# First modulation read by column blocks, five projections as their inputs arrive, the convolution ahead of the second modulation

### What is the reference?

```python
cond = jax.nn.silu(c)
mod = cond @ w_mod[l] + b_mod[l]                       # 1024 -> 6 * 1024
shift1, scale1, gate1, shift2, scale2, gate2 = jnp.split(mod, 6, axis=-1)
h = _modulate(_rmsnorm(x, norm1_g[l]), shift1, scale1) # h * (1 + scale) + shift
proj = h @ w_in[l]                                     # 1024 -> 2048
y_conv = conformer_conv(proj[..., 0:512], ...)         # GLU, causal depthwise conv of width 31, norm, swish
y_attn = moba_attention(q, k, v, rel_bias)             # from proj[..., 512:1280]
y_pool = multiscale_pool(proj[..., 1280:1536], ...)
y_sgu = spatial_gating(proj[..., 1536:2048], ...)
mixed = _rmsnorm(concatenate([y_conv, y_attn, y_pool, y_sgu]), mix_out_g)
x = x + gate1 * (mixed @ w_out[l])
h = _modulate(_rmsnorm(x, norm2_g[l]), shift2, scale2)
x = x + gate2 * moe_ffn(h, ...)                        # top 4 of 32 experts
return _rmsnorm(x, final_norm_g)
```

### What does the change do?

`w_mod`'s first two parts are read in four column blocks of 256 columns (all 1024 rows of both parts in two loads), into the slots of `w2_slots`, alternating with the loads of `w_in`, which no longer wait for the modulation. Each block is summed by VectorE on its own (8 operations on 512 elements), its four column sums are taken by TensorE between the row chunks, and its two row chunks are scaled and multiplied next. The small loads are issued from ScalarE's queue; x is first in SyncE's queue, in four parts. Five products instead of four take the chunks as they arrive, 16 instead of 12 products (BASE) are finished ahead of attention, and each step of attention carries two matmuls, in its first eight steps. VectorE does the convolution before part B of the second modulation.

```diff
-        acc0 = view(48, 2048)
+        acc0 = view(56, 2048).rearrange("p (c g n) -> p c g n", c=4, g=2)
...
+        wmod_c = a["w_mod"].rearrange("l (r p) (g n) -> p (l r) g n", p=P, g=6)
...
-        BASE = 12
-        TURN = (0, 1, 6, 7)
+        BASE = 16
+        WIDE = 5
+        MISC = 7
+        BANKS = (2, 3, 4, 5, 6, 0, 1, 7, 2, 3)
         def proj_bank(i):
-            return ps[:, 2 + i % 4 if i < BASE else 4 + i % 2, :]
+            return ps[:, BANKS[i] if i < len(BANKS) else 4 + i % 2, :]
+        def evacuated(i):
+            return sum(kind != "a" for kind, _, _ in PROJ[:i + 1])
...
-            sp.dma_start(cst[:], consts_d).then_inc(l_cst, 16)
-            for r, name in ((R_C, "c"), (R_N1, "norm1_g"), (R_N2, "norm2_g"), (R_MIX, "mix_out_g"), (R_CB, "conv_b")):
-                n = a[name].shape[1] // P
-                sp.dma_start(parms[r:r + n, :], a[name].rearrange("l (r q) -> (l r) q", q=P)).then_inc(l_par, 16)
-            sp.dma_start(parms[R_BMOD:R_BMOD + 48, :], a["b_mod"].rearrange("l (r q) -> (l r) q", q=P)).then_inc(l_par, 16)
-            sp.dma_start(taps_r[:], a["conv_w"].rearrange("l t (h q) -> (l t h) q", q=P)).then_inc(l_par, 16)
-            sp.dma_start(sgub_r[:], a["sgu_b"].rearrange("l h q -> (l h) q")).then_inc(l_par, 16)
-            sp.dma_start(relb[0:NBUCK, :], a["rel_bias"]).then_inc(l_par, 16)
-            sp.dma_start(relb[NBUCK:NBUCK + 1, :], consts_d[0:1, C_ONES:C_ONES + NH]).then_inc(l_par, 16)
-            sp.dma_start(buckets, buckets_d).then_inc(l_par, 16)
-            sp.dma_start(sguw_r, a["sgu_w"].rearrange("l h i j -> i (l h) j")).then_inc(l_par, 16)
-            for k in range(KC):
-                sp.dma_start(w1_slots[:, k, :].rearrange("p (g n) -> p g n", g=2), wmod_r[k][:, 0:2, :]).then_inc(l_w1[k], 16)
-                if k == 1:
-                    sp.dma_start(x_sb, x_rows).then_inc(l_x, 16)
-            for k in range(KC):
-                sp.wait_ge(s["v_mod0"], k + 1)
-                sp.dma_start(w1_slots[:, k, :], win_r[k]).then_inc(l_w1[k], 16)
+            for t in range(NT):
+                sp.dma_start(x_sb[:, t, :], x_rows[:, t, :]).then_inc(l_xt[t], 16)
+            for c in range(4):
+                if c >= 2:
+                    sp.wait_ge(s["v_mod0"], KC * (c - 1))
+                for g in range(2):
+                    sp.dma_start(w2_slots[:, 2 * (c % 2) + g, :].rearrange("p (r n) -> p r n", r=KC),
+                                 wmod_c[:, :, g, 256 * c:256 * c + 256]).then_inc(l_wm[c], 16)
+                for k in (2 * c, 2 * c + 1):
+                    sp.dma_start(w1_slots[:, k, :], win_r[k]).then_inc(l_w1[k], 32)
             for i in range(2 * KC):
-                if i >= 4:
+                if i < 4:
+                    sp.wait_ge(s["v_mod0"], KC * (3 + i // 2))
+                else:
                     sp.wait_ge(s["v_modB"], i - 3)
                 dst = w2_slots[:, i % 4, :].rearrange("p (g n) -> p g n", g=2)
...
-            pool.wait_ge(s["e_act"], BASE)
+            pool.wait_ge(s["e_act"], evacuated(13))
...
+            act.dma_start(cst[:], consts_d).then_inc(l_cst, 16)
+            for r, name in ((R_C, "c"), (R_N1, "norm1_g"), (R_N2, "norm2_g"), (R_MIX, "mix_out_g"), (R_CB, "conv_b")):
+                n = a[name].shape[1] // P
+                act.dma_start(parms[r:r + n, :], a[name].rearrange("l (r q) -> (l r) q", q=P)).then_inc(l_par, 16)
...
+            act.dma_start(sguw_r, a["sgu_w"].rearrange("l h i j -> i (l h) j")).then_inc(l_par, 16)
...
-            act.wait_ge(l_x, 16)
-            for t in range(NT):
+            for t in range(NT):
+                act.wait_ge(l_xt[t], 16)
                 nc.scalar.activation(rows[:, t, :], x_sb[:, t, :], ACT.Square, accum_out=st[:, t:t + 1]).then_inc(s["a_ss"], 1)
...
-            act.wait_ge(s["c_mod"], 1)
             for k in range(KC):
+                act.wait_ge(s["c_mod"], k // 2 + 1)
                 act.wait_ge(s["t_hT"], k + 1)
-                nc.scalar.activation(colsT[:, k, :], ps[:, TURN[k % 4], :], ACT.Identity, bias=mod[:, k:k + 1],
+                nc.scalar.activation(colsT[:, k, :], ps[:, k % 2, :], ACT.Identity, bias=mod[:, k:k + 1],
                                      scale=gs1[:, k:k + 1]).then_inc(s["a_hT"], 1)
...
-                    if (KC * j + KC - 1) // 4 == i:
+                    if (KC * j + KC - 1) // 2 == i:
...
-            for k in range(KC):
-                dve.wait_ge(l_w1[k], 16)
-                if k == 0:
-                    V.tensor_scalar(acc0, w1_slots[:, 0, :], cond[:, 0:1], None, ALU.mult).then_inc(s["v_mod0"], 1)
-                else:
-                    dve.wait_ge(s["v_mod0"], k)
-                    V.scalar_tensor_tensor(acc0, w1_slots[:, k, :], cond[:, k:k + 1], acc0, ALU.mult, ALU.add).then_inc(s["v_mod0"], 1)
-                if k == 3:
-                    dve.wait_ge(s["a_sd"], 1)
-                    link(V.reciprocal(st[:, 8:12], st[:, 4:8]))
-                    for t in range(NT):
-                        V.tensor_scalar(rows[:, t, :], x_sb[:, t, :], st[:, 8 + t:9 + t], None, ALU.mult).then_inc(s["v_xn"], 1)
-            dve.wait_ge(s["m_mod0"], 1)
-            link(V.tensor_tensor(mod[:, 0:16], ps[:, 2, 0:16], pc[:, R_BMOD:R_BMOD + 16], ALU.add))
-            V.scalar_tensor_tensor(gs1[:], mod[:, 8:16], 1.0, pc[:, R_N1:R_N1 + KC], ALU.add, ALU.mult).then_inc(s["c_mod"], 1)
             dve.wait_ge(s["t_wmix"], 1)
             V.tensor_tensor(wmixT, ps[:, 5, :].rearrange("p (h i) -> p h i", h=NH),
                             cst[:, None, C_TRI:C_TRI + P].to_broadcast([P, NH, P]), ALU.mult).then_inc(s["c_wmix"], 1)
-            dve.wait_ge(s["m_mod0"], 1)
+            dve.wait_ge(s["a_sd"], 1)
+            link(V.reciprocal(st[:, 8:12], st[:, 4:8]))
+            for t in range(NT):
+                V.tensor_scalar(rows[:, t, :], x_sb[:, t, :], st[:, 8 + t:9 + t], None, ALU.mult).then_inc(s["v_xn"], 1)
             link(V.memset(ypad[:, :, 0:PADT], 0.0))
+            cols1 = mod[:, 0:16].rearrange("p (g k) -> p g k", g=2)
+            bias1 = pc[:, R_BMOD:R_BMOD + 16].rearrange("p (g k) -> p g k", g=2)
+            sums1 = ps[:, MISC, 0:16].rearrange("p (g k) -> p g k", g=2)
+            for c in range(4):
+                dve.wait_ge(l_wm[c], 32)
+                for r in range(KC):
+                    w = w2_slots[:, 2 * (c % 2):2 * (c % 2) + 2, 256 * r:256 * r + 256]
+                    if r == 0:
+                        V.tensor_scalar(acc0[:, c, :, :], w, cond[:, 0:1], None, ALU.mult).then_inc(s["v_mod0"], 1)
+                    else:
+                        dve.wait_ge(s["v_mod0"], KC * c + r)
+                        V.scalar_tensor_tensor(acc0[:, c, :, :], w, cond[:, r:r + 1], acc0[:, c, :, :],
+                                               ALU.mult, ALU.add).then_inc(s["v_mod0"], 1)
+                dve.wait_ge(s["m_mod0"], c + 1)
+                k2 = slice(2 * c, 2 * c + 2)
+                link(V.tensor_tensor(cols1[:, :, k2], sums1[:, :, k2], bias1[:, :, k2], ALU.add))
+                V.scalar_tensor_tensor(gs1[:, k2], cols1[:, 1, k2], 1.0, pc[:, R_N1 + 2 * c:R_N1 + 2 * c + 2],
+                                       ALU.add, ALU.mult).then_inc(s["c_mod"], 1)
...
-            for c in range(KC):
-                mod_chunk(c)
             for c in range(2):
                 dve.wait_ge(s["p_proj"], 2 * c + 2)
...
+            for c in range(KC):
+                mod_chunk(c)
             dve.wait_ge(s["m_modA"], 1)
...
-                if k >= 4:
-                    pe.wait_ge(s["a_hT"], k - 3)
-                turn(TURN[k % 4], k, rows, None, s["t_hT"])
-            for k in range(4):
+                if k >= 2:
+                    pe.wait_ge(s["a_hT"], k - 1)
+                turn(k % 2, k, rows, None, s["t_hT"])
+            def column_sums1(c):
+                pe.wait_ge(s["v_mod0"], KC * (c + 1))
+                if c:
+                    pe.wait_ge(s["c_mod"], c)
+                for g in range(2):
+                    for j in range(2):
+                        at = 8 * g + 2 * c + j
+                        last = T.matmul(ps[:, MISC, at:at + 1], acc0[:, c, g, P * j:P * j + P], ones[:, 0:1], start=True, stop=True)
+                last.then_inc(s["m_mod0"], 1)
+            for k in range(2):
                 turn_x(k)
-            pe.wait_ge(s["v_mod0"], KC)
-            column_sums(2, acc0, s["m_mod0"])
...
                 if k == 0:
-                    j = i - 4 if i < BASE else i - 2
-                    if i == 0:
-                        pe.wait_ge(s["c_mod"], 1)
                     if i == 3:
                         pe.wait_ge(s["c_wmix"], 1)
-                    if j in (1, 3):
-                        pe.wait_ge(s["e_glu"], j // 2 + 1)
-                    elif j in (0, 2):
-                        pe.wait_ge(s["e_act"], j // 2 + 1)
-                    elif j >= 4:
-                        pe.wait_ge(s["e_act"], j - 1)
+                    if i == 7:
```

(40 more changed lines are left out.)

### What did one profiled run look like?

One profiled execution on the slowest core, in us unless ns is written; L12 is line 12 of the kernel. 1 busy time (PEld: TensorE's weight loads), 2 busy tenths in 40 slices (PEclk: granted clock), 3 DMA queues, 4 the chain that ended last, 5 costly groups with the idle time before them and its releaser, 6 DMA issues.

```text
span 1648.3 us, 22559 instructions
## 1 busy us (share of the span) xinstructions
PE 1524.2 (92%) x6943; PEld 1211.3 (73%) x6944; DVE 1404.3 (85%) x1145; ACT 1029.4 (62%) x833; POOL 202.6 (12%) x137
## 2 busy tenths in 40 slices
PE   1899999468999999999999999999999999999992
PEld 1555577457888888888888888888888888888871
DVE  4498766648999899999999999999999999999987
ACT  1113744236777777777777777777777777777761
POOL 1001542101010000000010000000100000001014
PEclk9998979579999999999999999999999999999996
DMA  9924330755888884778888888889888883888864
GB/s 336 418 109 132 149 106 39 282 222 217 364 362 361 364 360 202 310 323 347 357 360 354 362 359 360 334 336 373 363 361 371 367 368 152 323 364 355 331 248 192
DMA packets 80050, 494.21 MB, mean 300 GB/s; under 512 B 13714, under 2 KB 14454, under 8 KB 26172
## 3 DMA queue, kind: packets, MB, share of 16 engines
q1 hardware_dynamic: 48908, 331.15, 49.1%
q10 hardware_dynamic: 19008, 138.42, 20.9%
q0 software_dynamic: 12112, 24.37, 4.2%
HBM read 489.15 MB, written 25.44 MB: 312 GB/s over the span
## 4 chain that ended last, share of the span: by engine, by line
PE 83%; DVE 9%; DMA 5%; issue 1%; ACT 1%; SPq 1%; DVEq 0%; ACTq 0%; POOLq 0%
PE ps L1531 30%; PE ps L1560 23%; PE ps L1534 15%; DMA w_slots<-in_w_mod 3%; DVE arena L857 2%; PE ps L1507 2%; PE ps L1514 2%; PE ps L1525 2%; PE ps L1284 2%; DMA arena<-h_scratch,cur_tok 2%; PE ps L1406 2%; PE ps L1497 2%; PE ps L1287 1%; PE ps L1550 1%; DVE arena L816 1%
## 5 line engine op out<-in xcount | busy, mean ns | idle before, releaser
L713 ACT ACTIVATE w_ring<-w_slots 128x2048 fp32r<-128x2048 f32 x272 | 521.6, 1919 | 259.1 <-PE ps L1534 168.6
L1095 DVE TENSOR_TENSOR w_ring<-w_slots,w_ring 128x2048 fp32r<-128x2048 f32 x272 | 616.5, 2287 | 75.3 <-ACT w_ring L713 71.1
L1531 PE MATMUL ps<-w_ring,xT 128*128 128x512 f32 x2176 | 554.2, 397 | 0.0
L1531 PEld LDWEIGHTS ps<-w_ring,xT 128*128 128x128 f32 x2176 | 405.0, 189 | 85.2 <-issue 0.3
L1560 PE MATMUL ps<-w_ring,aT 128*128 128x512 f32 x1632 | 383.5, 394 | 0.0
L1560 PEld LDWEIGHTS ps<-w_ring,aT 128*128 128x128 f32 x1632 | 307.0, 188 | 67.2 <-DVE w_ring L1101 0.4
L1101 DVE TENSOR_TENSOR w_ring<-w_slots,w_ring 128x2048 fp32r<-128x2048 f32 x136 | 308.2, 2287 | 25.5 <-ACT w_ring L717 25.5
L717 ACT ACTIVATE w_ring<-w_slots 128x2048 fp32r<-128x2048 f32 x136 | 261.1, 1922 | 62.8 <-PE ps L1534 53.7
L1534 PE MATMUL ps<-w_ring,xT 128*128 128x512 f32 x1088 | 292.0, 390 | 0.0
L1534 PEld LDWEIGHTS ps<-w_ring,xT 128*128 128x128 f32 x1088 | 204.2, 188 | 44.2 <-DVE w_ring L1095 0.5
L477 POOL DMA_INDIRECT ys_scratch<-arena,cur_out x33 | 63.5, 1925 | 901.8 <-ACT arena L708 901.8
(11 more groups left out here) (254 smaller groups left out, 1231.3 us busy)
## 6 DMA issues: line engine op xcount, KB each, us to landing
w_slots<-in_exp_w SPq DMA_DIRECT2D x260, 1024.0 KB, 10.0
w_slots<-in_exp_w ACTq DMA_DIRECT2D x132, 1024.0 KB, 7.1
w_slots<-in_w_mod SPq DMA_DIRECT2D x16, 1024.0 KB, 18.6
w_slots<-in_w_in SPq DMA_DIRECT2D x8, 1024.0 KB, 20.9
w_slots<-in_w_mod SPq DMA_DIRECT2D x16, 512.0 KB, 5.2
w_slots<-ys_scratch SPq DMA_DIRECT2D x4, 2048.0 KB, 11.5
w_slots<-in_w_out SPq DMA_DIRECT2D x4, 1024.0 KB, 4.8
arena<-in_x SPq DMA_DIRECT2D x1, 2048.0 KB, 14.6
```

What stands on the lines that cost most here:

```text
L713: nc.scalar.activation(w_ring[:, (k + off) % NRING, HI, :], w1_slots[:, k, :], ACT.Copy).then_inc(h_w1, 1)
L1095: V.tensor_tensor(w_ring[:, r, LO, :], w1_slots[:, k, :], w_ring[:, r, HI, :].bitcast(F32), ALU.subtract).then_inc(d_w1, 1)
L1531: T.matmul(ps[:, n, :], xT[:, x, k, :], w_ring[:, r, HI, 512 * n:512 * n + 512], start=False, stop=False)
```

### How long did it take before?

| what | value |
|---|---|
| median of 3 runs | 1650.4 us |
| the profiled execution's own time | 1650.13 us |
| its span in the profile | 1648.3 us |
| mean granted TensorE clock | 0.964 of full speed |
| TensorE (PE) busy | 1524.2 us, 92% |
| VectorE (DVE) busy | 1404.3 us, 85% |
| ScalarE (ACT) busy | 1029.4 us, 62% |
| GpSimd (POOL) busy | 202.6 us, 12% |
| HBM read, written | 489.15 MB, 25.44 MB |

### Did it help?

New time over old: 1.0139, so slower.

The changed kernel takes 1672.35 us (median of 4 runs, 1672.22 to 1675.15), the kernel before 1650.64 us beside it: 21.7 us slower, a ratio of 1.0139 with a 95% interval of 1.0127 to 1.0152 (the ratios here and below are not quotients of the two medians, which would be 1.0132).

A forecast was written before the change was run, and what follows sets the result against it. TensorE was taken to bound the kernel around the change, before attention and in its first twelve rounds. Terms: -15.5 + 27.5 + 7.5 - 10.5 = +9 us, so 1660 us, 1649 to 1671 in 8 of 10 cases.

The forecast's parts named there:

- Main cause: Before attention: four whole projections (32 matmuls) move there from attention's rounds, adding 27.5 us.
- about 49 us with its latencies: Attention's first twelve rounds: fall from 59.7 only to about 49 us, as VectorE has 43.3 us there; 10.5 us saved.
- up to 8 us on the slow side: Attention's rounds: TensorE's granted clock may fall once they are thinner, costing up to 8 us more, outside the sum.
- the start of the first product: Kernel's start: first product near 37 us instead of after 51.6 us, 15.5 us sooner.
- the term for the stops: Before attention: column sums, addition and scaling interrupt TensorE four times, about 3 us each; with two more transposed chunks net 7.5 us.
- gains nothing: Before attention: moving the convolution ahead gains nothing, as VectorE ends at 141 us but TensorE has products until 144.5.
- What follows is unchanged: After attention's first twelve rounds: no change in time, so no term in the sum.

### Why the prediction got the direction right and the size wrong

The forecast was 1660 us, 1649 to 1671; measured were 1672.35 us, 21.7 us above the kernel before instead of 9 us, outside the range.

Main cause, forecast and borne out. The change moves four whole projections (32 matmuls, 27.5 us) out of attention's first twelve rounds (a round is one head-and-chunk step) into the stretch before attention, where TensorE is busy nearly without a gap. Done alone in the kernel before, this costs 15.3 us (ratio 1.0101, 1.0079 to 1.0123): the first attention score is 27.4 us later, and the twelve rounds shrink only from 58.6 to 48.2 us. In the changed kernel they shrink to 49.2 us: 9.3 us given back, where 10.5 us had been forecast. The rounds were full of TensorE's work before (58.55 of 58.55 us busy) and are not after (39.7 of 49.2 us).

The forecast had the rounds at "about 49 us with its latencies", because VectorE has some 43 us of its own there. VectorE's 41.9 busy us are indeed a floor. But of the other 7.3 us part may be TensorE's clock: it fell from 0.97 to 0.78 of full speed in the rounds, TensorE works at about half speed in 16 of the 49.2 us, and 24.0 us of the chain of waits are TensorE's. The forecast had kept that fall outside its sum, as up to 8 us on the slow side. In another trace with the same rounds (VectorE's old order put back) the chain is mostly VectorE's, 29.8 of 47.6 us against TensorE's 10.1, so the two engines' chains lie close together. That the size came out may be in part luck; no run separates the latencies from the clock.

The step that failed most is the start of the first product: "I put that product near 37 us: 15.5 us sooner". It started at 42.9 us, 9.7 us sooner, 5.8 us short. The argument moved the small loads (parameters and constants) to another queue and put any delay of their landing at nothing, without a reason. They had stood ahead of the large loads on one queue and landed by 14.0 us; issued from a second queue beside x and the first weight block they landed at 21.8 us, and the chain of ScalarE and VectorE to the first product hangs on them. With the small loads put back ahead of the large ones the first product started at 35.5 us and the kernel took 1665.7 us, 6.7 us less. The Trainium skill, "DMA: Bandwidth & Descriptors", section "Queues, rings and completion order", says that each DMA engine takes turns between the queues it has work for; by that rule small loads beside large ones on another queue get a share and no precedence, and the traces agree (21.8 against 14.4 us).

The second step that failed is the term for the stops, at which TensorE leaves its products to take column sums of the modulation and waits for the result: "four times for about 3 us each", with two more transposed chunks "net 7.5 us". The first stop lies ahead of the first product. Each of the three others took 2.05 us, sums included, so less than 3 us by itself. What was missing is the clock behind it: after a stop with 1.26 us of pure idle time the granted clock is 0.73 in the next five products, which take 6.25 instead of 4.29 us. So such a stop costs 4.0 us, the three cost 12.0 us, and with 0.9 us for the transposed chunks the stretch grew, beside the 27.5 us, by 12.8 us: 5.3 us more than forecast. Three stops of 3 us and the chunks would have been 9.9 us; how the forecast came down to 7.5 us it does not say. With the column sums issued between running products, the stops and the slow products behind them went together, and the kernel took 1662.2 us, 10.2 us less. The prediction did name the clock as a risk, but only for attention's rounds.

Convolution "gains nothing": right. With VectorE's old order put back alone the time is unchanged (1672.6 us). The reason given, that TensorE ends after VectorE, was right by only 0.4 us (155.5 against 155.1 us; forecast 144.5 against 141), which is luck. With 12 products ahead of attention but the new order kept, the kernel took 1678.7 us, 6.3 us more, with TensorE idle for 24.7 us; with 12 products ahead and the old order it took 1663.6 us, 8.7 us less. Put back alone, the order looked harmless and the moved products looked like a gain.

The forecast did not ask whether the column blocks pay at all. In the kernel with 12 products ahead and the old order, only they, the fifth early product and the loads are new, and it still takes 12.3 us more than the kernel before. Its first product is 10.4 us earlier, but VectorE now waits for TensorE's sums after the second, third and fourth block (22.6 us in all) and is done with the first modulation at 82.6 instead of 51.6 us; the convolution starts 14.0 us later and the first score comes 14.0 us later. The early start of TensorE was paid for on VectorE's chain. Some of that is the late small loads again (with them first, the changed kernel's VectorE is done with the first modulation 6.6 us earlier); the blocks by themselves were not tested.

"What follows is unchanged": nearly. The stretch from the thirteenth score to the first transpose of the mixed rows took 31.6 instead of 29.9 us at a clock of 0.61 instead of 0.67; that this is the clock's doing was not tested.

The sum with the measured terms, up to that transpose: -9.7 (first product) + 27.5 (moved projections) + 12.8 (stops and chunks) - 0.5 (from the second modulation's column sums to the first score) - 9.3 (rounds) + 1.8 (what follows) = +22.6 us, where the profiles have +22.5 us.

### What carries over to other kernels?

Ask of both stretches which engine is full before moving work from one to the other: work taken from a stretch comes back at most down to its second busiest engine, here VectorE with 41.9 of the 49.2 us that were left. When two engines' chains meet at one point, undoing either alone may show nothing or a loss; run both alone and together. When one engine's work is cut into blocks so that another can start early, count also how long the first then waits between its blocks, and what stands behind it (here the convolution, 14.0 us later). Before starting an engine earlier, look for what else its first instruction waits for, and issue short preparing steps (sums, add, scale) between running matmuls rather than between groups of them, since a stop cost its length here (2.05 us) and then nearly as much again in clock (1.96 us).

### What did the runs show of the hardware?

The granted clock behind the same short stop differs from execution to execution. In one program (the changed kernel with VectorE's old order) five executions took 1663.5 to 1675.9 us; in the fastest, which is the profiled one, the products behind two inner stops took 4.56 us each, in the changed kernel's trace 6.25 us, after the same 1.26 us of idle time and with the same instructions of TensorE up to there. Behind the third such stop the same 68 matmul records took 29.45 us in the kernel with 12 products ahead and VectorE's old order, and 31.15 us in the other two. The Trainium skill, "TensorE: Matmul & The Clock Gate", section "Part 1: The HAM clock gate", says of a kernel's start that the number of slow matmuls varies from run to run; these traces show the like behind a stop (4.56 and 6.25 us).

At the first products the granted clock reads 1.00 from 42.85 to 49.05 us while ten matmul records take 6.19 us, about as long as at 0.73 later (6.25 us) and longer than at 1.00 later (4.46 us): the matmuls' own durations were the better witness.

From the router's last matmul to the end the eight profiles have between 1341.5 and 1348.0 us, with no edit in that part. So terms of some us were read from the stretches that the edit touches, not from the totals of single executions.
